# Leaving the sixteen meta tokens out of the last layer's projections, storing in parts, and loading the meta tokens inside the norm

**Trace summary.** The page is one execution under the profiler, slowest core; times in us unless marked ns, Lnnn a source line. Parts: engine busy times, 40 slices in busy tenths (PEclk is TensorE's granted clock), DMA queues, the critical chain, the costliest instruction groups (busy, mean ns, idle before and its releaser), DMA issues. The chain is left out here.

```text
span 4817.1 us, 55649 instructions
## 1 busy us (share of the span) xinstructions
PE 3915.7 (81%) x19691; PEld 2800.5 (58%) x19691; DVE 3020.0 (63%) x6086; ACT 1903.7 (40%) x4163; POOL 1048.7 (22%) x950
## 2 busy tenths in 40 slices
PE   7794697777777777685877777789989998899999
PEld 3584563223232222384632322689979987898899
DVE  7567556676676666567666765556566573565564
ACT  7532323333333333342433333445434353444553
POOL 0006214444444444104144443000010003000000
PEclk9896799999999999996899999999989997899999
DMA  9420139999999999530699999325524540254244
GB/s 381 150 88 0 53 143 421 421 417 418 414 414 414 417 415 412 241 117 18 233 421 421 419 416 413 106 68 170 163 79 154 163 149 1 79 167 148 72 160 139
DMA packets 205622, 1143.57 MB, mean 237 GB/s; under 512 B 23952, under 2 KB 25488, under 8 KB 106528
## 3 DMA queue, kind: packets, MB, share of 16 engines
q0 software_dynamic: 110592, 805.36, 40.5%
q1 hardware_dynamic: 94752, 334.65, 21.2%
HBM read 1138.87 MB, written 1.05 MB: 237 GB/s over the span
## 5 line engine op out<-in xcount | busy, mean ns | idle before, releaser
L1298 PE MATMUL bank<-rows,diag 128*128 128x512 f32 x2304 | 1086.3, 617 | 366.6 <-ACT diag L1357 356.6
L398 PE MATMUL bank<-x_high,w_high 128*128 128x272 f32 (+3 forms) x3560 | 1115.6, 313 | 97.2 <-DVE x_low L481 59.8
L398 PE MATMUL bank<-x_high,w_low 128*128 128x272 f32 (+3 forms) x3560 | 1095.5, 308 | 0.0
L398 PE MATMUL bank<-x_low,w_high 128*128 128x272 f32 (+3 forms) x3560 | 1093.9, 307 | 0.0
L1298 PEld LDWEIGHTS bank<-rows,diag 128*128 128x128 f32 x2304 | 425.2, 194 | 1020.4 <-ACT diag L1357 568.5
L1404 DVE CUSTOM_DVE_ANT_0 junk<-rows,hT 128x1024 f32<-128x1024 f32 x576 | 705.5, 1225 | 411.4 <-DMA rows<-in_peer_uv,expert 402.2
L423 ACT CAST w_high<-ring 128x1024 fp32r<-128x1024 f32 (+2 forms) x541 | 555.6, 1029 | 892.7 <-PE bank L398 879.7
L466 DVE TENSOR_TENSOR w_low<-ring,w_high 128x1024 fp32r<-128x1024 f32 (+2 forms) x541 | 647.7, 1199 | 373.2 <-ACT w_high L423 371.9
L1254 POOL DMA_INDIRECT rows<-in_peer_uv,expert x576 | 619.9, 1076 | 1093.3 <-PE bank L1298 789.0
L398 PEld LDWEIGHTS bank<-x_high,w_high 128*128 128x128 f32 (+1 forms) x3560 | 680.1, 191 | 150.6 <-issue 76.2
L398 PEld LDWEIGHTS bank<-x_low,w_high 128*128 128x128 f32 (+1 forms) x3560 | 681.9, 192 | 22.8
(11 more groups left out here) (396 smaller groups left out, 4560.6 us busy)
## 6 DMA issues: line engine op xcount, KB each, us to landing
ring<-in_w_gate_up SPq DMA_DIRECT2D x176, 512.0 KB, 3.4
ring<-in_w_mod SPq DMA_DIRECT2D x96, 512.0 KB, 5.3
ring<-in_w_in SPq DMA_DIRECT2D x64, 512.0 KB, 3.4
ring<-in_fox_w_in SPq DMA_DIRECT2D x64, 512.0 KB, 3.4
ring<-in_w_down SPq DMA_DIRECT2D x64, 512.0 KB, 3.5
ring<-in_peer_wq SPq DMA_DIRECT2D x32, 512.0 KB, 3.3
ring<-in_gdn_w_in SPq DMA_DIRECT2D x32, 512.0 KB, 4.3
ring<-in_w_down SPq DMA_DIRECT2D x32, 384.0 KB, 3.5
```

What stands on the lines that cost most here:

```text
L398: last = pe.matmul(k.bank[c % outs_banks][0:m, 0:nt], w[:, slot, cols], xx[:, t, t0:t0 + nt], start=(t == 0 and n_pass == 0), stop=(t == K ...
L1298: last = pe.matmul(k.bank[2 * (i % 2) + half][:, :], diag[:, n % 4, :], slot(n)[:, D + half * 512:D + (half + 1) * 512], start=(e == 0), s ...
```

**Old kernel.**

| what | value |
|---|---|
| median of 3 runs | 4823.83 us (4818.63 to 4828.02) |
| the profiled execution's own time, and its span | 4818.93 us, 4817.1 us |
| TensorE matmuls busy | 3915.7 us (81% of the span) |
| VectorE, ScalarE, GpSimd busy | 63%, 40%, 22% |
| DMA over the span | 237 GB/s |
| store of the result: size, issue to landing | 1024.0 KB, 4.8 us |
| load of the meta tokens: issue to landing | 3.0 us |

**Task.**

```python
def swiglu(h, w_gate_up, w_down):
    gu = h @ w_gate_up                      # 1024 x (2 * 2816)
    gt, up = gu[..., :D_FF], gu[..., D_FF:]
    return ((jax.nn.silu(gt) * up) @ w_down).astype(h.dtype)

def second_block(x, meta_tokens, ...):
    h = jnp.concatenate([meta, x], axis=1)              # 16 + 256 tokens
    for i in range(DEPTH_2):                            # 4 layers: fox, gla, gdn, fox
        y = rmsnorm(h, norm_mix[i])
        ...                                             # mixer, ends in o @ w_out
        h = h + mix
        h = h + swiglu(rmsnorm(h, norm_ffn[i]), w_gate_up[i], w_down[i])
    return h[:, N_META:]
```

**Patch.** The last layer's output, gate, up and down projections take the 256 columns from column 16 on. The down projection's stage of that layer also stores: SyncE waits for each of the eight evictions and stores its 128 KB, in place of one store of 1 MB in a stage of its own. The load of the meta tokens moves from its own stage into the stage of the norm.

```diff
-def rms_norm(k, name, x, T, gain, out):
+def rms_norm(k, name, x, T, gain, out, sp_side):
...
+        @block.sync
+        def _(sp):
+            sp_side(sp, s)
...
             for u in range(made_from, made_to):
                 sp.wait_ge(k.low_made, count(u))
                 load_unit(k, sp, u + RING)
+            if sp_end is not None:
+                sp_end(sp, s)
...
-def project_residual_2(k, name, x, n_units=1, split_x=None):
+def project_residual_2(k, name, x, n_units=1, split_x=None, t0=0, out=None):
+    T = T2 - t0
+
+    def sp_end(sp, s):
+        for c in range(KD):
+            sp.wait_ge(s.took, c + 1)
+            sp.dma_start(out[:, c, :], k.Y[:, c, t0:T2]).then_inc(k.stored, 16)
+        sp.wait_ge(k.stored, 16 * KD)
+
+    stream(k, name, [(n_units, P, 0, T)] * KD, x,
+           lambda dve, c, bank, s: dve.tensor_tensor(k.Y[:, c, t0:T2], bank[:, 0:T], k.Y[:, c, t0:T2], ALU.add),
+           split_x=split_x, tables=True, sp_end=None if out is None else sp_end)
...
-    project_residual_2(k, "fox_out", H[:, :, 0:T2])
+    t0 = META if j == 1 else 0
+    project_residual_2(k, "fox_out", H[:, :, t0:T2], t0=t0)
...
-def swiglu(k, gain):
+def swiglu(k, gain, t0=0, out=None):
+    T = T2 - t0
...
-        stream(k, "gate_up", [(1, P, 0, T2)] * (2 * KF), k.Y[:, :, :], evict, signals="gated hidden high low", gain=gain,
+        stream(k, "gate_up", [(1, P, 0, T)] * (2 * KF), k.Y[:, :, t0:T2], evict, signals="gated hidden high low", gain=gain,
                act_side=act_side, dve_side=dve_side)
-        project_residual_2(k, "down", high[:, :, :], 3, split_x=(high, low))
+        project_residual_2(k, "down", high[:, :, :], 3, split_x=(high, low), t0=t0, out=out)
...
-    with stage(k, "meta", "loaded") as (block, s):
-        @block.sync
-        def _(sp):
-            sp.dma_start(k.Y[:, :, 0:META], a.meta).then_inc(s.loaded, 16)
-            sp.wait_ge(s.loaded, 16)
+    def sp_side(sp, s):
+        sp.dma_start(k.Y[:, :, 0:META], a.meta).then_inc(s.loaded, 16)
+        sp.wait_ge(s.loaded, 16)
...
+        if i < 3:
+            swiglu(k, gain("norm_ffn_2", i))
+        else:
+            swiglu(k, gain("norm_ffn_2", i), META, out)
...
-        store(k, k.Y[:, :, META:T2], out)
```

More of the change, by code:

```diff
@@ L265, in dve_scale @@
         last.then_inc(s.scaled, 1)
-def rms_norm(k, name, x, T, gain, out):
+def rms_norm(k, name, x, T, gain, out, sp_side):
     norm = Norm(k, x, T, gain, None, out)
-    with ExitStack() as es, stage(k, name, norm.signals) as (block, s):
+    with ExitStack() as es, stage(k, name, norm.signals + " loaded") as (block, s):
         norm.place(es)
+        @block.sync
+        def _(sp):
+            sp_side(sp, s)
         @block.scalar
@@ L323, in stream @@
 def stream(k, name, outs, x, evict, signals="", gain=None, norm=None, split_x=None, ahead=True, tables=False,
-           pe_side=nothing, act_side=nothing, dve_side=nothing, pool_side=None, sp_side=None):
+           pe_side=nothing, act_side=nothing, dve_side=nothing, pool_side=None, sp_side=None, sp_end=None):
     first, n_units = k.used, sum(o[0] for o in outs)
@@ L1429, in first_block @@
             peer(k, a, l, (2, 3), Norm(k, k.X[:, :, SEQ:TWO], SEQ, second(gain(1)), second(shift(24)), k.H[:, :, SEQ:TWO]))
-def project_residual_2(k, name, x, n_units=1, split_x=None):
-    stream(k, name, [(n_units, P, 0, T2)] * KD, x,
-           lambda dve, c, bank, s: dve.tensor_tensor(k.Y[:, c, :], bank[:, 0:T2], k.Y[:, c, :], ALU.add),
-           split_x=split_x, tables=True)
+def project_residual_2(k, name, x, n_units=1, split_x=None, t0=0, out=None):
[8 more added lines that the diff above has]
+           split_x=split_x, tables=True, sp_end=None if out is None else sp_end)
 def turn_values(k, values, v, at, job):
@@ L2509, in _ @@
                     act.copy(four(o, g)[:, :, t0:t0 + n], heads4(k.bank[4 + g], P, n)).then_inc(s.out, 1)
-def swiglu(k, gain):
+def swiglu(k, gain, t0=0, out=None):
+    T = T2 - t0
     with ExitStack() as es:
[L2516 to L2519, removed]
+        high, low = (sbuf(k, es, n, [P, KF, T], F32R) for n in ("hidden_high", "hidden_low"))
+        gate = sbuf(k, es, "gate", [P, 3, T])
+        up = sbuf(k, es, "up", [P, 2, T])
+        hidden = sbuf(k, es, "hidden", [P, 3, T])
         def join(dve, j, s):
@@ L2534, in evict @@
                     join(dve, j - 1, s)
-                return dve.tensor_tensor(gate[:, j % 3, :], bank[:, 0:T2], root[:, :], ALU.mult)
+                return dve.tensor_tensor(gate[:, j % 3, :], bank[:, 0:T], root[:, :], ALU.mult)
             if j >= 2:
                 make_low(dve, j - 2, s)
-            return dve.tensor_tensor(up[:, j % 2, :], bank[:, 0:T2], root[:, :], ALU.mult)
+            return dve.tensor_tensor(up[:, j % 2, :], bank[:, 0:T], root[:, :], ALU.mult)
         def dve_side(dve, s):
@@ L2554, in act_side, with second_block @@
                     act.copy(high[:, j - 1, :], hidden[:, (j - 1) % 3, :]).then_inc(s.high, 1)
-        stream(k, "gate_up", [(1, P, 0, T2)] * (2 * KF), k.Y[:, :, :], evict, signals="gated hidden high low", gain=gain,
+        stream(k, "gate_up", [(1, P, 0, T)] * (2 * KF), k.Y[:, :, t0:T2], evict, signals="gated hidden high low", gain=gain,
                act_side=act_side, dve_side=dve_side)
-        project_residual_2(k, "down", high[:, :, :], 3, split_x=(high, low))
+        project_residual_2(k, "down", high[:, :, :], 3, split_x=(high, low), t0=t0, out=out)
 def join_blocks(k, a):
-    with stage(k, "meta", "loaded") as (block, s):
-        @block.sync
-        def _(sp):
-            sp.dma_start(k.Y[:, :, 0:META], a.meta).then_inc(s.loaded, 16)
-            sp.wait_ge(s.loaded, 16)
+    def sp_side(sp, s):
+        sp.dma_start(k.Y[:, :, 0:META], a.meta).then_inc(s.loaded, 16)
+        sp.wait_ge(s.loaded, 16)
     g = k.small("final_g")
-    rms_norm(k, "final", k.X[:, :, SEQ:TWO], SEQ, lambda c: [(0, SEQ, g[:, c:c + 1])], k.Y[:, :, META:T2])
-def second_block(k, a):
+    rms_norm(k, "final", k.X[:, :, SEQ:TWO], SEQ, lambda c: [(0, SEQ, g[:, c:c + 1])], k.Y[:, :, META:T2], sp_side)
+def second_block(k, a, out):
     gain = lambda name, i: k.small(name)[:, i * KD:(i + 1) * KD]
@@ L2576, in second_block @@
         (lambda: fox(k, a, i // 3, before), lambda: gla(k, a, before), lambda: gdn(k, a, before))[i % 3]()
-        swiglu(k, gain("norm_ffn_2", i))
+        if i < 3:
+            swiglu(k, gain("norm_ffn_2", i))
+        else:
+            swiglu(k, gain("norm_ffn_2", i), META, out)
 def build(nc, a, out, debug=None):
@@ L2636, in build @@
         open_weights(k, es)
-        second_block(k, a)
-        store(k, k.Y[:, :, META:T2], out)
+        second_block(k, a, out)
         for _ in range(3):
             settle(k, 1)
[L2643 to L2649, removed]
 def features(v):
```

**Forecast.** TensorE was taken as the limit where the change acts. Columns 8.2, input splitting 0.5, meta load 3.3 and last store 1.9 sum to 13.9 us saved, for a predicted 4810 us, range 4804 to 4817 us.

**Effect.** Run time stayed within half a per cent, down by 0.35%.

The changed kernel took 4804.59 us (median of 7 runs, 4801.96 to 4811.58) against 4818.63 us for the kernel before in the same number of runs (4808.72 to 4828.02); the ratio is 0.9965, with a 95% interval of 0.9951 to 0.9979. By the ratio that is faster by 16.9 us, with 10.1 to 23.6 us as its interval; the two medians themselves lie 14.0 us apart. The time lies inside the predicted range, close to its low end.

A forecast was written before the change was run, and what follows sets the result against it.

The forecast's parts named there:

- TensorE is the limit there: In the last layer's projections TensorE sets the pace; sixteen columns fewer save about 4.4 to 4.8 ns per matmul.
- the column term: Last layer's output, gate, up and down projections: 1776 narrower matmuls at 4.6 ns each give 8.2 us.
- narrower splitting of the inputs: At the head of each projection, splitting fewer input columns gives an estimated 0.5 us.
- The meta load: Between the two blocks: with the load inside the norm, which outlasts it, 3.3 of 3.4 us go.
- the last store's landing: At the kernel's end: only the last 128 KB follows the last eviction, landing in 2.9 us against 4.8 for 1 MB.
- The way to a slower kernel: Shorter gaps keep TensorE at half clock: 92 ns more for 250 matmuls, 23 us, time 4833 us; chance of slower 0.03.
- the end: After the last matmul: storing seven of eight parts while TensorE still works saves 1.9 us.

**Why the prediction had the causes right and two of its terms too small.**

The main cause of the gain is the width of the last layer's matmuls: 1776 of them became 16 columns narrower, and TensorE, which is busy without a gap in the steady part of those projections (50.00 of 50 us in down), starts each one 5 to 6 ns sooner. In gate and up the distance between starts fell from 126.1 to 120.0 ns (1056 matmuls, 6.4 us), in the output projection from 126.1 to 119.9 ns (192, 1.2 us), in down from 125.2 to 120.0 ns (528, 2.7 us). That is 10.3 us of the 10.4 us by which these stages are shorter; the whole profiled span is shorter by 16.2 us. With the narrower projections alone these stages took 220.11 us against 231.98 before, of which 1.3 us are a stretch at the half clock that was missing there; with the two other parts of the change alone they took 231.96.

**TensorE is the limit there, and fewer columns shorten the distance.** The prediction held this, and it is shown. With 240 columns, fewer than the change leaves, the distance in gate and up fell to 112.2 ns with the same weights loaded and split, so neither the weight loads nor the splitting of the weights bounds the loop at 256. The Trainium skill's page "TensorE: Matmul & The Clock Gate", section "Back-to-back issue gap", puts the isolated gap, for N columns, at N/2.4 + 2.5 ns for a warm array (the full clock), and at N/1.2 ns for a cold one (the half clock). By the first, an estimate, 256 columns would cost 109.2 ns and 272 would cost 115.8, 6.7 ns apart. Here they cost 120.0 and 126.1 ns, 6.1 ns apart: the difference nearly agrees, the level doesn't, and the measurement decides. By the second, again an estimate, 256 columns would cost 213 ns, and the trace agrees with 212 to 213 ns at the half clock. For 240 columns it would give 200 ns, and there the trace has 213.

**The step that failed first: the size of the column term.** It was forecast as 1776 matmuls at 4.6 ns, 8.2 us, with 0.5 us for narrower splitting of the inputs; the closer starts measured 10.3 us, and TensorE's pauses ahead of the three projections shrank by under 0.2 us in all. The distance at 272 columns was taken as 124.4 ns, 50 us divided by the 402 matmuls that a window of down listed. But such a count includes matmuls that are already running at the window's left edge. A matmul is recorded with 0.288 us and the next starts 0.125 us later, so about 2.3 are counted too many: 399.7 give the 125.1 ns that the starts themselves show. The same excess is seen after the change, with 419 in 50 us where 120.0 ns make 417. And the distance in down was taken for gate and up too, which hold 1056 of the 1776 matmuls and run at 126.1 ns with the same 272 columns. Why the same width costs 1 ns more there was not tried.

**The meta load.** 3.3 us was forecast for putting the load inside the norm, and 3.43 us was measured from the first block's last matmul to the norm's matmul (10.62 us before, 7.18 after). With the load inside the norm and the store in parts, but all 272 columns, it was 7.18 us too. The load lands while the norm squares and adds, and nothing waits for it.

**The second step that failed: the last store's landing.** It was put at 2.9 us, near the 3.0 us that the load of the meta tokens took, though that moves only 64 KB and in the other direction; the last 128 KB of the result landed after 1.9 us, against 4.8 us for 1 MB. With the issue 0.27 us sooner after the last eviction begins (0.45 us against 0.72), the end of the kernel came 3.1 us earlier behind the last matmul instead of 1.9. The seven other parts were issued between 4790.7 and 4795.3 us, while TensorE worked on the last output (until 4796.3 us), as forecast.

**The half clock.** The way to a slower kernel was that TensorE might stay at its 1.2 GHz level longer, at a price of up to 23 us. It did not: in the four projections some thirty matmuls ran at the half level before the change and after it. But one stretch of them moved. After a pause of 2.8 us between gate and up and down, the changed kernel's down projection ran its first matmuls at the full level, then some sixteen at the half one, which cost it 1.5 us. Windows view of the start of down, first after, then before (PEclk, the granted clock, is the third number from the end):

```profile
4731.50:4734.50 3.00, 2.99 (x19) 3.00 (x20) 0.96 (x1) 0.83 (x1) 0.00 (x0) 0.72 0.10 14
```

```profile
4743.30:4746.30 3.00, 2.93 (x23) 2.96 (x24) 0.96 (x1) 0.83 (x1) 0.00 (x0) 1.00 0.09 13
```

And the timeline of TensorE of the changed kernel, where the level changes:

```profile
4732.53 0.28 PE L404 MATMUL bank<-hidden_high,w_low 128*128 128x256 f32 x1
4732.65 0.29 PE L404 MATMUL bank<-hidden_high,w_high 128*128 128x256 f32 x1
...
4733.17 0.41 PE L404 MATMUL bank<-hidden_high,w_high 128*128 128x256 f32 x1
4733.38 0.41 PE L404 MATMUL bank<-hidden_low,w_high 128*128 128x256 f32 x1
```

The kernel before had a pause of 2.9 us at the same place and no such stretch; it had one of some fifteen matmuls at the start of gate and up instead, where the changed kernel had none, worth 1.3 us. The windows view there, first before, then after:

```profile
4605.30:4609.30 4.00, 3.93 (x19) 3.96 (x20) 3.58 (x8) 4.00 (x10) 0.00 (x0) 0.57 0.03 12
```

```profile
4601.30:4604.30 3.00, 2.92 (x22) 2.95 (x23) 2.73 (x7) 3.00 (x7) 0.00 (x0) 1.00 0.10 38
```

The two cancel within 0.2 us, by luck: with the narrower projections alone, neither place had such a stretch, so the width alone does not bring it about. What does is left open.

**The sum.** 3.4 + 10.4 + 3.1 = 16.9 us is what the parts give in the two traces; 13.9 us was forecast. Nearly all of the 3 us between them are the column term (10.4 against 8.7) and the end (3.1 against 1.9). The whole time is too coarse to tell the two sums apart: the ratio gives 16.9 us too, but with an interval of 10.1 to 23.6 us, and the medians of seven lie 14.0 us apart; that this is near the forecast says nothing for its terms. The forecast time was counted from a median of three runs, 4823.83 us, which seven runs put at 4818.63; against that base the same sum would have stood 5 us lower. How much hides in a single time is seen in code that the change does not touch: from the norm's matmul to the last layer's output projection six profiled kernels took between 1542.03 and 1548.40 us, a spread of 6.4 us, more than either of the two smaller parts of the change gained.

**What to carry to other kernels.**

Where one engine has no gap, price a change by the distance between starts of successive instructions, taken in the very stage that changes and over many of them; a count in a window includes what was already running at its edge. When a change is worth a few tenths of a per cent, split both traces at common instructions and compare the stretches: unchanged code wandered here by more than a small part gains. Work whose result nobody reads is worth cutting even in small shares, and the wait for a last store is shortened by sending all but its last part while the compute still runs.

**What the runs showed that was not expected.**

The cost of a column is uneven. In gate and up, with nothing changed but which columns are taken, 240, 256, 264 and 272 columns started 112.2, 120.0, 120.8 and 126.1 ns apart: 0.49 ns for a column between 240 and 256, 0.1 between 256 and 264, 0.66 between 264 and 272. At the half clock the distance is 212 to 213 ns at 256 columns, 220 at 264 and 226 to 227 at 272, that is 0.83 ns for every column with nothing on top; but at 240 columns it is 213 ns, no shorter than at 256. At the full clock, twice as fast, half of 0.83 ns for every column leaves some 11 to 13 ns on top at all four widths. What adds them, what makes the steps uneven, and what holds 240 columns back at the half clock alone, these runs don't tell.
